# The first expert layer routes its x stream on raw rows, and each group's spread moves behind the up products

## The edit

The first expert layer takes for its x stream what the second one had for its only stream: a scaled router, partial logits of raw x taken beside the last output products, a norm applied to the summed logits, tokens scaled by their norm as they are turned, and gathered rows modulated as they leave PSUM. The context stream keeps its normalized rows. Apart from that, in the first expert layer only, the spread of the group before and the turns of a group's weights are issued after the up products (and after the turns of the next group's rows) and no longer between gate and up; ScalarE and VectorE follow that order.

```diff
@@ TensorE
                     gate_positions()
                     from_act()
                     fourier_channels(dftd)
+                    if stream:
+                        from_dve()
+                        shift_and_pairs(0)
 
                 attend(0, 2 * T if stream else T, beside)
                 if stream == 1:
-                    w = use(("out2", 0, 1)).rearrange("p (c n) -> p c n", c=4)
-                    finish([(w[:, k, :], yT[:, 4 + k, :]) for k in range(4)], moe_buffers[0].mhT, False, 0,
-                           moe_buffers[0].mstd)
+                    finish_and_route(0, moe_buffers[0].mstd)
...
-            def shift_and_pairs():
-
-                wr = v3(wrt, P, DC, NE)
+            def shift_and_pairs(layer):
+
+                wr = v3(wrt, layer * P, DC, NE)
                 b = bank_for_dve()
                 for c in range(DC):
-                    mm(b[:, 0:NE], mod(3, 3, c).to_broadcast([P, P]), wr[:, c, :], start=(c == 0), stop=(c == DC - 1))
+                    mm(b[:, 0:NE], mod(2 + layer, 3, c).to_broadcast([P, P]), wr[:, c, :], start=(c == 0), stop=(c == DC - 1))
...
+            def finish_and_route(layer, six):
+
+                w = use(("out2", layer, 1)).rearrange("p (c n) -> p c n", c=4)
                 parts = bank_for_dve()
...
             def route_both():
...
                 turn_tokens(hT, 0)
-                logits_of(logits, wr, hT, [0, 2 * NE])
-                n["h"] += 1
-                n["fresh"] = True
-                logits_of(logits, wr, mhT, [NE, 3 * NE], pe_to_dve)
+                from_dve()
+                b = bank_for_dve()
+                for t in range(NT):
+                    mm(b[:, t * NE:(t + 1) * NE], logit_parts[0][:, t * P:(t + 1) * P], expert_sums,
+                       signal=pe_to_dve if t else None)
+                logits_of(bank_for_dve(), wr, hT, [0, NE], pe_to_dve)
                 turn_tokens(hT, 1)
...
                 for t in range(NT):
-                    turn_tokens(mhT, t)
+                    turn_tokens(xT, t)
                 stay_busy(9)
...
@@ TensorE, experts
-                        if kind == 0:
+                        if kind == 0 and layer == 1:
 
                             if g:
                                 spread(g - 1)
                             turn_weights(g)
                     pe.drain().then_inc(gu_done, 1)
...
                     if g < NG - 1:
                         (gather if layer else turn_fetched)(g + 1)
+                    if layer == 0:
+                        if g:
+                            spread(g - 1)
+                        turn_weights(g)
@@ ScalarE
                 def take_tokens(s, t):
                     for half in range(2):
                         b = job()
-                        nc.scalar.copy(m.xtok[s][:, t, half * 512:(half + 1) * 512], b[:, :]).then_inc(act_read, 1)
-
-                norm_sums(xT, m.mstd, m.mhT)
+                        nc.scalar.activation(m.xtok[s][:, t, half * 512:(half + 1) * 512], b[:, :], ACT.Identity,
+                                             scale=token_roots[:, t:t + 1] if s else 1.0).then_inc(act_read, 1)
+
+                preload(ACT.Sqrt)
+                squares(xT, m.mhT)
+                b = job()
+                nc.scalar.activation(token_roots, b[:, 0:NT], ACT.Sqrt, bias=eps, scale=1.0 / D).then_inc(act_read, 1)
+                act.drain().then_inc(act_made_for_dve, 1)
                 take_tokens(0, 0)
-                norm_shift(m.mhT, m.mxn, lambda c: mod(2, 3, c))
                 preload(ACT.Exp)
...
-                            if layer == 0:
+                            if s == 0:
                                 nc.scalar.copy(xs[s][:, 4 * half:4 * half + 4, :],
...
@@ VectorE
+            def scale_router(layer):
+
+                dve.wait_ge(row_loads, 32)
+                tt(scaled_router[:, :, 0:NE], v3(wrt, layer * P, DC, NE), bc(ac(8, 0, 8), 2, [P, DC, NE]), ALU.mult)
+                dve.drain().then_inc(dve_made_for_pe, 1)
...
             def route_both():
                 m = moe_buffers[0]
-                link(scale_cols(8, 2, 4))
-                norm(xT, m.mhT, m.mxn, m.mstd, lambda c: ac(8, c))
...
+                nc.vector.tensor_copy(logit_parts[0], b[:, 0:T]).then_inc(dve_read, 1)
+                dve.drain().then_inc(dve_made_for_pe, 1)
+                from_act()
+                link(nc.vector.reciprocal(token_roots, token_roots))
+                b = job()
+                for t in range(NT):
+                    ins = stt(affs[:, t, 1, :], b[:, t * NE:(t + 1) * NE], token_roots[:, t:t + 1], shifted_logits,
+                              ALU.mult, ALU.add)
...
-                    if g:
-                        add_spread(g - 1)
-                    n["moe_bank"] += ns
+                    if layer == 1:
+                        if g:
+                            add_spread(g - 1)
+                        n["moe_bank"] += ns
                     for i, s in enumerate(streams):
                         dve.wait_ge(hid_silu, halves_ + g * ns + i + 1)
                         tt(hid[s], hid[s], banks[2 * s + 1][:, :], ALU.mult).then_inc(hid_ready, 1)
                     if g < NG - 1:
                         n["moe_bank"] += 2 * ns
+                    if layer == 0:
+                        if g:
+                            add_spread(g - 1)
+                        n["moe_bank"] += ns
```

More of the change, by code:

```diff
@@ L501, in program @@
         expert_sums = group_sums[:, 0:NE]
-        logit_parts = scr[:, 5 * T:6 * T]
+        logit_parts = [moe_buffers[0].mxn[:, 5, :], scr[:, 5 * T:6 * T]]
         affs = small[:, 128:192].rearrange("p (t s e) -> p t s e", t=NT, s=2)
@@ L1627, in mixers @@
                 settle()
-            def shift_and_pairs():
-                wr = v3(wrt, P, DC, NE)
+            def shift_and_pairs(layer):
+                wr = v3(wrt, layer * P, DC, NE)
                 b = bank_for_dve()
                 for c in range(DC):
-                    mm(b[:, 0:NE], mod(3, 3, c).to_broadcast([P, P]), wr[:, c, :], start=(c == 0), stop=(c == DC - 1))
+                    mm(b[:, 0:NE], mod(2 + layer, 3, c).to_broadcast([P, P]), wr[:, c, :], start=(c == 0), stop=(c == DC - 1))
                 for two in range(2):
                     for hi in range(2):
-                        o = MODO[3] + (3 * 8 + hi) * 2
+                        o = MODO[2 + layer] + (3 * 8 + hi) * 2
                         for kind, cols in enumerate((acol[:, 64 + hi:64 + hi + 7:2], mods[:, o:o + 13:4])):
@@ L1712, in beside @@
                     fourier_channels(dftd)
-                    shift_and_pairs()
+                    shift_and_pairs(1)
                 attend(1, 2 * T, beside)
-                w = use(("out2", 1, 1)).rearrange("p (c n) -> p c n", c=4)
+                finish_and_route(1, six_last)
+                settle()
+            def finish_and_route(layer, six):
+                w = use(("out2", layer, 1)).rearrange("p (c n) -> p c n", c=4)
                 parts = bank_for_dve()
@@ L1728, in logits_beside @@
                            signal=pe_to_dve if j == DC - 1 else None)
-                finish([(w[:, k, :], yT[:, 4 + k, :]) for k in range(4)], moe_buffers[1].mhT, False, 0, six_last,
+                finish([(w[:, k, :], yT[:, 4 + k, :]) for k in range(4)], moe_buffers[layer].mhT, False, 0, six,
                        logits_beside, True)
-                settle()
             def turn_tokens(h, t):
@@ L1741, in route_both @@
             def route_both():
-                mhT, exs = moe_buffers[0].mhT, moe_buffers[0].rows
-                pe.wait_ge(row_loads, 32)
+                exs = moe_buffers[0].rows
                 wr = v3(wrt, 0, DC, NE)
                 pe.wait_ge(h_ready, n["h"] * DC)
-                logits = bank_for_dve()
                 turn_tokens(hT, 0)
-                logits_of(logits, wr, hT, [0, 2 * NE])
-                n["h"] += 1
-                n["fresh"] = True
-                logits_of(logits, wr, mhT, [NE, 3 * NE], pe_to_dve)
+                from_dve()
[4 more added lines that the diff above has]
+                logits_of(bank_for_dve(), wr, hT, [0, NE], pe_to_dve)
                 turn_tokens(hT, 1)
@@ L1775, in route_last @@
                 for t in range(NT):
-                    mm(b[:, t * NE:(t + 1) * NE], logit_parts[:, t * P:(t + 1) * P], expert_sums,
+                    mm(b[:, t * NE:(t + 1) * NE], logit_parts[1][:, t * P:(t + 1) * P], expert_sums,
                        signal=pe_to_dve if t else None)
@@ L2514, in experts @@
                 for g in range(NG):
-                    if g:
-                        n["moe_bank"] += 4 * ns
-                    take_weights()
+                    if layer == 1:
+                        if g:
+                            n["moe_bank"] += 4 * ns
+                        take_weights()
                     act.wait_ge(gu_done, groups + g + 1)
@@ L3187, in mixers @@
```

(19 more changed lines are left out.)

## The computation

```python
def modulate_2(x, shift, scale):
    return rms_norm(x) * (1 + scale) + shift

def expert_choice_moe(h, w_router, w_gate, w_up, w_down):
    b, n, d = h.shape
    cap = EC_FACTOR * n // N_EXPERTS                 # 2 * 256 // 16 = 32
    aff = jax.nn.softmax(jnp.einsum('bnd,de->bne', h, w_router).astype(jnp.float32), axis=-1)
    g, idx = lax.top_k(jnp.swapaxes(aff, 1, 2), cap)
    xs = jax.vmap(lambda hb, ib: hb[ib])(h, idx)
    hid = jax.nn.silu(jnp.einsum('becd,edf->becf', xs, w_gate)) * jnp.einsum('becd,edf->becf', xs, w_up)
    y = jnp.einsum('becf,efd->becd', hid, w_down) * g[..., None].astype(h.dtype)
    return jax.vmap(lambda yb, ib: jnp.zeros((n, d), h.dtype).at[ib.reshape(-1)].add(yb.reshape(-1, d)))(y, idx)
...
        x = x + g1 * (jnp.concatenate([ya, yb, yc], axis=-1) @ w_out[l])
...
        x = x + g2 * expert_choice_moe(modulate_2(x, sh2, sc2), w_router[l], w_gate[l], w_up[l], w_down[l])
        if not last:
            xc = xc + cg2 * expert_choice_moe(modulate_2(xc, csh2, csc2), w_router[l], w_gate[l], w_up[l], w_down[l])
```

## The kernel as it stood

| | before |
|---|---|
| time, median of 3 runs (range) | 1625.99 us (1621.8 to 1628.13) |
| the profiled execution: its own time, span | 1625.62 us, 1623.8 us |
| TensorE matmul busy | 1496.2 us (92%) |
| VectorE busy, ScalarE busy | 691.8 us (43%), 340.4 us (21%) |
| chain that ended last, by engine | PE 70%, DMA 17%, issue 3%, ACT 3% |
| routing and first gather of the first expert layer | 1004 to 1039 us from the span's start |
| stage 1028.6 to 1039.3 (gather of the first group) | DMA engines busy 0.02, 5 GB/s |
| stage 1053 to 1255 (groups of the first expert layer) | DMA engines busy 1.03, 407 to 410 GB/s |

### One profiled run, no edit

How to read it: one execution, slowest core, us unless ns; L and a number is a source line. 1 busy time by engine, 2 the same in 40 slices (tenths; PEclk the granted TensorE clock), 3 DMA queues, 4 the chain that set the end, 5 groups by cost and what they waited for, 6 DMA issues and landing times.

```text
span 1623.8 us, 21896 instructions
## 1 busy us (share of the span) xinstructions
PE 1496.2 (92%) x9217; PEld 1067.6 (66%) x9217; DVE 691.8 (43%) x1592; ACT 340.4 (21%) x812; POOL 112.7 (7%) x133
## 2 busy tenths in 40 slices
PE   6999999999998999999999999999978999995656
PEld 3786888888766888888778869634423776742212
DVE  2335476777236487887224244212202523310111
ACT  3144300000215410010242253201000443311100
POOL 0005000000005010000201130000000103000000
PEclk8999999999999999999999999999999999998888
DMA  9759789985862757875633435599999635699997
GB/s 358 237 208 332 290 306 332 343 327 219 255 169 105 260 197 269 310 269 188 232 132 123 163 148 235 199 409 409 408 409 403 213 133 208 259 404 409 409 409 309
DMA packets 171190, 446.42 MB, mean 275 GB/s; under 512 B 8874, under 2 KB 22868, under 8 KB 171092
## 3 DMA queue, kind: packets, MB, share of 16 engines
q1 hardware_dynamic: 168880, 439.32, 72.8%
q0 software_dynamic: 864, 3.15, 0.6%
q10 hardware_dynamic: 1348, 2.55, 0.4%
HBM read 441.85 MB, written 3.15 MB: 274 GB/s over the span
## 4 chain that ended last, share of the span: by engine, by line
PE 70%; DMA 17%; issue 3%; ACT 3%; POOL 2%; PEld 2%; DVE 1%; SPq 1%; PEldq 1%; ACTq 0%; DVEq 0%; POOLq 0%
PE bank L722 68%; DMA ring<-in_w_gate 5%; DMA scr<-in_w_up 4%; DMA ring<-in_w_down 3%; PE bank L733 2%; PEld bank L722 2%; POOL scr L2557 2%; DMA scr<-in_w_gate 1%; DMA scr<-in_w_down 1%; DMA ring<-in_l_w_in 1%; SPq L654 1%; PEldq L1894 0%; ACTq L2318 0%; POOL scr L2569 0%; ACT scr L2496 0%
## 5 line engine op out<-in xcount | busy, mean ns | idle before, releaser
L722 PE MATMUL bank<-hT,ring 128*128 128x256 f32 (+1 forms) x2352 | 456.7, 382 | 1.6 <-DMA ring<-in_l_w_in 1.0
L722 PEld LDWEIGHTS bank<-hT,ring 128*128 128x128 f32 (+1 forms) x2352 | 375.3, 177 | 81.4 <-issue 11.0
L722 PE MATMUL bank<-scr,ring 128*128 128x256 f32 (+4 forms) x1788 | 381.3, 378 | 2.8 <-ACT scr L2210 0.9
L722 PEld LDWEIGHTS bank<-scr,ring 128*128 128x128 f32 (+2 forms) x1788 | 315.6, 185 | 54.5 <-issue 9.3
L2716 DVE SCALAR_TENSOR_TENSOR scr<-scr,csil 128x512 f32<-128x512 f32 x420 | 293.3, 753 | 3.2
L722 PE MATMUL bank<-ring,scr 128*32 128x512 f32 (+5 forms) x1472 | 176.9, 569 | 33.0 <-DMA ring<-in_w_down 18.3
L722 PE MATMUL bank<-scr 128*32 128x512 f32 (+8 forms) x1408 | 187.7, 435 | 14.2 <-ACT scr L2525 3.9
L722 PEld LDWEIGHTS bank<-scr 128*32 128x32 f32 (+4 forms) x1408 | 109.1, 149 | 85.6 <-issue 70.5
L722 PEld LDWEIGHTS bank<-ring,scr 128*32 128x32 f32 (+2 forms) x1472 | 65.6, 118 | 134.4 <-issue 85.3
L2557 POOL TENSOR_SCALAR scr<-scr,small 128x256 f32<-128x256 f32 (+2 forms) x88 | 79.7, 921 | 654.9 <-DVE small L2805 524.0
L2118 ACT ACTIVATE scr<-bank 128x256 f32<-128x256 f32 x42 | 16.1, 383 | 415.2 <-PE bank L722 415.2
(11 more groups left out here) (325 smaller groups left out, 1056.9 us busy)
## 6 DMA issues: line engine op xcount, KB each, us to landing
ring<-in_w_down SPq DMA_DIRECT2D x25, 2048.0 KB, 24.1
scr<-in_w_ada SPq DMA_DIRECT2D x23, 2048.0 KB, 9.8
ring<-in_w_gate SPq DMA_DIRECT2D x23, 2048.0 KB, 17.8
scr<-in_w_up SPq DMA_DIRECT2D x19, 2048.0 KB, 23.8
scr<-in_l_mod_w SPq DMA_DIRECT2D x14, 2048.0 KB, 16.3
ring<-in_w_up SPq DMA_DIRECT2D x13, 2048.0 KB, 23.9
ring<-in_l_mod_w SPq DMA_DIRECT2D x10, 2048.0 KB, 11.9
ring<-in_l_ffn_wg SPq DMA_DIRECT2D x10, 2048.0 KB, 12.9
```

The source lines that it names most:

```text
L722: ins = nc.tensor.matmul(out, lhsT, rhs, start=start, stop=stop, skip_group_check=True)
```

## Forecast, written ahead of the run

It took routing to bound the layer until the first gate product, then the full DMA stream. Terms -4 + 2 + 3, about +1, less about 2 for overlap, meant no measurable change: 1625 us, range 1617.5 to 1631.5.

## On the chip

Change in run time: +0.18%.

The changed kernel took 1628.17 us (median of 20 runs, 1625.14 to 1633.9), the kernel before 1624.93 us (20 runs): a ratio of 1.0018, 95% interval 1.0011 to 1.0025. It is slower by some 3 us, little but beyond the noise. The profiled execution took 1628.23 us with a span of 1626.4 us.

What follows compares the result with a forecast made beforehand.

Steps and rivals of the forecast that it cites:

- 2 us net from the new routing: First expert layer: routing on raw rows saves about 4 us, against plus 2 us for the pair and shift products.
- 2 us of overlap: Taken off the sum of about +1 us: about 2 us for overlap not credited in the other terms.
- The limits: First expert layer: routing is the path until the first gate product releases a slot, then full DMA engines (share 1.03).
- delays of groups two and three are caught up: Moved spread in groups two and three of the first expert layer: a delay there is caught up.
- The spread in the last group: After the last up piece lands: new order needs 27 us against the stream's 24 us, so plus 3 us.
- The routing's saving: Last residual's end to turned scores: some 10 us instead of 14.3 us, a saving of about 4 us.
- the term for the pair and shift products: In an attention stage without TensorE slack: 32 small products, 2 to 3.5 us, partly in gaps, so plus 2 us.
- From the scores to the first gate product I expect no change: First expert layer, between the scores and the first gate product: no change in time claimed.

## Looking back

### Why the forecast of no change was wrong

The main cause of the measured loss of 3.2 us is the end of the first expert layer, whose experts run in four groups. There the moved spread makes TensorE, and no longer the transfers, end last: with the moved spread alone, and the routing as before, the kernel took 1627.71 us, 2.9 us above the kernel before, and in its trace the layer ended some 2.5 us later than the landing of its last weights asked for. With the old order put back in the last group alone the changed kernel came down to 1625.20 us. The forecast had this cost about right, at 3 us. What failed is what was set against it, 2 us net from the new routing and 2 us of overlap: with the new routing alone, and the spread where it was, the kernel took 1626.74 us, 1.9 us above the kernel before.

Point by point:

- The limits were read rightly. The DMA share stayed at 1.03 from 1060 us to 1255 us, the stream of weights moved with the first gate product (counted from the last Fourier products ahead of the attention, that product came 2.8 us later and the last down piece, by an estimate from the last up piece, some 3.1 us), and the forecast that delays of groups two and three are caught up held in the main: with the spread moved in these groups and not in the last one, TensorE waited for the last transfer again, and the way from the first gate product to the end of the layer took 220.6 us, against 219.8 us with the new routing and no spread moved, and 223.0 us in the changed kernel.
- The spread in the last group was forecast at plus 3 us and cost 2.5 us, again by that estimate: from the start of the last up piece to the end of the layer 28.3 us, where the stream's path asks for 20.5 + 5.3 = 25.8 us.
- The routing's saving was forecast at 4 us, from the end of the residual to the turn of the scores. It was 3.2 us in the changed kernel's trace and 4.4 us with the new routing alone. The mechanism was right; the difference between the two is the granted clock in the context logits, which took 5.96 us after, 4.70 us with the routing alone, and 3.64 us before.
- The step that failed is the term for the pair and shift products (32 short records of TensorE that give the routing its shift and the gathered rows their modulation), sized as plus 2 us, "partly in gaps". They cost 4.1 us: the last residual came 51.26 us after the start of the last Fourier products ahead of the attention, instead of 47.20 us. Of this 2.4 us are the products themselves, in line on TensorE, and 1.6 us come behind them, where the next attention scores ran at a granted clock of 0.64 and took 4.64 us instead of 3.04 us. Without these products the changed kernel took 1624.20 us, 3.9 us less by the ratios. So on the way to the first gate product they alone eat the whole saving of the routing.
- "From the scores to the first gate product I expect no change" missed 1.9 us in the profiled execution: 22.73 us where it had been 20.84 us, from the turn of the scores on. 1.4 us of it is the first half of the gather (5.43 us for 4.04 us of products), at a granted clock of 0.70. With the new routing alone this stretch took 21.13 us, with the same gather products at 1.00, so most of it belongs to the clock of the execution and need not be the change's.
- The second step that failed, of the same size: "less about 2 for overlap that I have not credited" had no row under it. The rows gave a sum of plus 1 with the products in gaps, and plus 2.5 with the products in full. In the stage just behind, from 980 to 1004 us, TensorE had been busy 24.00 of 24.00 us, and where the products went in it had a single wait of 0.7 us.

The sum from those Fourier products to the end of the layer, from the two traces: +4.1 (last residual) - 3.2 (scores) + 1.9 (gather) + 0.3 (stream) + 2.5 (last group) = +5.6 us, and 308.64 - 303.05 = 5.6 us is what the traces differ by. That the time moved by 3 us and not by 5.6 us is in part luck. The profiled span differs by only 2.6 us: the trace of after is 0.5 us ahead at those products (956.00 against 956.47 us), and from the end of the layer to the end of the span it is 2.5 us shorter, in instructions that the change leaves as they were. There the first attention scores of the second expert layer took 3.04 us after and 4.68 us before, and its first gather 4.04 us and 5.56 us, both by the clock. So the 1.6 us that the scores of the first layer lose and the 1.4 us that its gather loses come back at the same two places of the second layer. The six kernels traced split by it: this last stretch is 361.6 to 362.0 us long in the three that have the small products in the first layer, and 362.6 to 365.6 us in the three that have not. Whether the change brings this about, or whether it is one execution against another, one trace of each kernel doesn't settle.

The Trainium skill, page "TensorE: Matmul & The Clock Gate", section "Part 1: The HAM clock gate", describes two levels of TensorE's clock, 1.2 and 2.4 GHz, with the lower one as the default that activity releases. This case agrees as far as it goes: stretches run at 1.00, at 0.50 (the second layer's scores with the moved spread alone, 5.79 us instead of 3.04 us) or between the two on the mean, and the same gather products took 4.04 us at 1.00 and 5.43 us at 0.70. What the rows add is that the clock could fall behind products of 16 and 4 columns that left TensorE no idle time (busy 2.53 of 2.53 us): it did so in the first layer in all three kernels that have them there, and in the second layer, where all six have them, in three.

### What to carry to other kernels

Where a stage is bound by a stream of weights, look at its last group by itself: work that costs nothing between the early pieces can lie on the path when it stands behind the last up piece, with only the down products to come, and the test is whether the last products still wait for their transfer. Small products put "beside" a stage in which TensorE has no idle time were paid in full here, and in one of the two layers of each trace a second time by the granted clock of what follows; price them from the rows at full length, and look for the same products elsewhere in the trace before the clock is counted as theirs. A credit for overlap needs a row with a gap in it.

### What was not expected of the hardware

- After some 2.5 us of products with 16 and 4 columns the next wide ones (512 columns) of the first expert layer ran at a granted clock of 0.63 to 0.64: 4.61 to 4.68 us in three kernels, 3.04 us at 1.00 in the three without such products at that place. In the second layer, with the same products in all six, they took 3.04 us at 1.00 in the former three and 4.47 to 5.79 us at 0.50 to 0.67 in the latter.
- The clock of the same instructions differs from one kernel's profiled execution to another: the 32 records of the context logits took 5.96, 5.46, 4.82 and 4.70 us in the four kernels with the new routing, 3.64 us in the two with the old one, where they come earlier. That is up to 2.3 us on the path, as much as the change's own terms.
